# Half projection units behind the expert rows, the convolution a batch late, and an eleventh row slot lent by the residual buffers

## The diff under test

Batches 5, 9, 13, 14 and 15 of tile 0 do one projection half behind the row products; VectorE's convolution and gating product (the "mixer") of a batch's halves run in the next batch; at batch 16 the branch products go behind the rows, and the wait for the convolution moves from the residual's product to them. The two residual buffers x1, together as large as one row, serve as an eleventh slot for rows 11 to 47 of tile 0 and 17 to 59 of tile 1; the residuals are loaded after that. The buffer of the pair's gate sigmoids moves by 512 elements.

```diff
+SPARE = RING + WIDE
+LENT = ((11, 48), (SEL + 17, SEL + 60))
+JOINS = {LENT[0][0]: (SPARE,), LENT[1][0]: (SPARE,), (TILES - 2) * SEL + RING: tuple(range(RING, RING + WIDE))}
+RESIDUAL_AT, PAIR_RESIDUAL_AT = 13, 17
...
+        free = list(JOINS.get(r, ())) + free
+        slot = free.pop(0)
+        if slot == SPARE and not any(a <= r < z for a, z in LENT):
+            slot = free.pop(0)
         places.append((slot, laps.get(slot, 0), held.get(slot)))
         held[slot], laps[slot] = r, laps.get(slot, 0) + 1
+        free.append(slot)
...
-        sgm = front[:, 5632:6656].rearrange("p (k n) -> p k n", k=2)
+        sgm = front[:, 5120:6144].rearrange("p (k n) -> p k n", k=2)
...
+            if slot == SPARE:
+                return x1[:].rearrange("p t n -> p (t n)")
...
             batch()
+            before.get("proj", nothing)(f, late)
...
+        LATE = {5: ((5, 1),), 9: HALVES[9], 13: HALVES[13], 14: ((10, 1),), 15: ((11, 1),)}
...
+                halves = tuple(half for half in HALVES.get(b, ()) if half not in late)
...
                     before.get("gate units", nothing)(1, GATES[b])
-                    before.get("gates", nothing)(1, GATES[b])
+                    if b > PRIME_AT:
+                        before.get("gates", nothing)(1, GATES[b])
...
+                after.get("mixer", nothing)(1, HALVES.get(b - 1, ()))
+                if b == PRIME_AT:
+                    before.get("gates", nothing)(1, GATES[b])
...
+                if b == RESIDUAL_AT:
+                    after.get("second residual", nothing)()
...
-                    if b == 3:
+                    if b == PAIR_RESIDUAL_AT:
                         after.get("residual", nothing)()
...
+                if SEL * j + at == LENT[0][0]:
+                    pool.wait_ge(v_done, 1)
+                elif SEL * j + at == LENT[1][0]:
+                    pool.wait_ge(out_stored, 16)
+                    pool.wait_ge(v_done, by_pe_before(NBATCH) + 1)
...
+            def load_second():
+                eng.wait_ge(*used(last_lent(0)))
+                load_residual(1)
...
             def load_pair():
-                eng.wait_ge(out_stored, 16)
+                eng.wait_ge(*used(last_lent(1)))
                 load_residual(2)
-                eng.wait_ge(v_done, by_pe_before(NBATCH) + 1)
                 load_residual(3)
...
-                eng.wait_ge(conv_done, 2 * min(f + 1, 2))
...
+                if d == 0:
+                    eng.wait_ge(conv_done, 2 * (f + 1))
```

More of the change, by code:

```diff
@@ L63, with last_lent @@
 PAIR_AT = NORM_AT + 1
+SPARE = RING + WIDE
+LENT = ((11, 48), (SEL + 17, SEL + 60))
+JOINS = {LENT[0][0]: (SPARE,), LENT[1][0]: (SPARE,), (TILES - 2) * SEL + RING: tuple(range(RING, RING + WIDE))}
+RESIDUAL_AT, PAIR_RESIDUAL_AT = 13, 17
 def row_places():
-    held, laps, places = {}, {}, []
+    free, held, laps, places = list(range(RING)), {}, {}, []
     for r in range(TILES * SEL):
[L70 to L76, removed]
+        free = list(JOINS.get(r, ())) + free
+        slot = free.pop(0)
+        if slot == SPARE and not any(a <= r < z for a, z in LENT):
+            slot = free.pop(0)
         places.append((slot, laps.get(slot, 0), held.get(slot)))
         held[slot], laps[slot] = r, laps.get(slot, 0) + 1
+        free.append(slot)
     return places
 PLACES = row_places()
+def last_lent(i):
+    return max(r for r in range(*LENT[i]) if PLACES[r][0] == SPARE)
 def parts_of(n):
@@ L228, in hybrid_block @@
         idx_ready = sem("idx_ready")
-        row_in = [sem(f"row_in{i}") for i in range(RING + WIDE)]
+        row_in = [sem(f"row_in{i}") for i in range(RING + WIDE + 1)]
         arg_ready = sem("arg_ready")
@@ L275, in row_of, with used @@
             slot = PLACES[r][0]
+            if slot == SPARE:
+                return x1[:].rearrange("p t n -> p (t n)")
             return rows[:, slot, :] if slot < RING else front[:, 2 * D * (slot - RING):2 * D * (slot - RING + 1)]
+        def used(r):
+            n, s = r // BATCH, r % BATCH
+            if s < BATCH - by_dve(n):
+                return v_done, by_pe_before(n) + s + 1
+            return acc_done, by_dve_before(n) + s - (BATCH - by_dve(n)) + 1
         def query_bank(f, h):
@@ L318, in nothing, with attention @@
             pass
-        def attention(n, units, f, before, after, batch):
+        def attention(n, units, f, before, after, batch, late=()):
             stages = [(h,) if 0 <= h < SB_HEADS else () for h in (n, n - 1, n - 2)]
@@ L325, in attention @@
             batch()
+            before.get("proj", nothing)(f, late)
             for phase, part in (("values", stages[2]), ("sums", stages[1]), ("logits", stages[0]),
-                                ("weights", stages[1]), ("proj", units)):
+                                ("weights", stages[1]), ("proj", units + late)):
                 after.get(phase, nothing)(f, part)
@@ L398, in step @@
             if j == 0 and b < PAIR_AT:
-                halves = HALVES.get(b, ())
+                late = LATE.get(b, ())
+                halves = tuple(half for half in HALVES.get(b, ()) if half not in late)
                 if b == PRIME_AT:
@@ L411, in step @@
                 if 6 <= b < PRIME_AT:
-                    attention(b - 6, halves, 1, before, after, one_batch)
+                    attention(b - 6, halves, 1, before, after, one_batch, late)
                 else:
@@ L415, in step @@
                     one_batch()
-                    after.get("proj", nothing)(1, halves)
+                    before.get("proj", nothing)(1, late)
+                    after.get("proj", nothing)(1, halves + late)
+                after.get("mixer", nothing)(1, HALVES.get(b - 1, ()))
+                if b == PRIME_AT:
+                    before.get("gates", nothing)(1, GATES[b])
                 if b in GATES:
@@ L554, in gather @@
                 slot, _, held = PLACES[SEL * j + at]
-                if slot >= RING and held is None:
-                    pool.wait_ge(om_mm, 4)
[L557 to L562, removed]
+                if SEL * j + at == LENT[0][0]:
[3 more added lines that the diff above has]
+                    pool.wait_ge(v_done, by_pe_before(NBATCH) + 1)
+                elif slot >= RING and held is None:
+                    pool.wait_ge(om_mm, 4)
+                if held is not None:
+                    pool.wait_ge(*used(held))
                 nc.gpsimd.indirect_dma_start(
@@ L607, in head_scale @@
                 rsqrt_mean(rstd[:, 0:n], rstd[:, 0:n], pf[:, 0, 0:n], -1.0 / D).then_inc(rstd_ready, 1)
-                load_residual(g)
+                if g == 0:
+                    load_residual(0)
             def load_residual(f):
                 eng.dma_start(x1[:, f % 2, :], x[P * f:P * (f + 1), :]).then_inc(res_in, 16)
+            def load_second():
+                eng.wait_ge(*used(last_lent(0)))
+                load_residual(1)
             def load_pair():
-                eng.wait_ge(out_stored, 16)
+                eng.wait_ge(*used(last_lent(1)))
                 load_residual(2)
-                eng.wait_ge(v_done, by_pe_before(NBATCH) + 1)
                 load_residual(3)
@@ L798, in _ @@
                            "values": attended, "gate units": gates, "root": root, "norm": norm, "query": query,
-                           "residual": load_pair, "pair gates": pair_gates, "pair out": pair_out,
+                           "second residual": load_second, "residual": load_pair, "pair gates": pair_gates, "pair out": pair_out,
                            "pair root": pair_root, "pair norm": pair_norm, "scores": scores,
@@ L818, in head, with first_mixer, mixer @@
                                              op0=ALU.mult, op1=ALU.mult).then_inc(h_ready, 1)
-            def proj(g, halves):
+            def first_mixer(g, halves):
+                if g == 0:
+                    mixer(g, halves)
+            def mixer(g, halves):
                 for u, half in halves:
@@ L1048, in _ @@
                     before={"norm": norm, "pair norm": pair_norm},
-                    after={"head": head, "proj": proj, "logits": attn, "sums": sums, "weights": weights_of,
-                           "gates": gates, "topk": topk, "tile": scale_out, "end": last,
+                    after={"head": head, "proj": first_mixer, "mixer": mixer, "logits": attn, "sums": sums,
+                           "weights": weights_of, "gates": gates, "topk": topk, "tile": scale_out, "end": last,
                            "pair branches": pair_branches})
```

## What the kernel has to compute

```python
h = rmsnorm(h_res, norm1_g)
proj = h @ w_in                               # b_a, c_a, u_a, q, k, v, gate_a, gate_b
y_a = (b_a * causal_dwconv(c_a * u_a, conv_w)) @ w_branch_a
y_b = stick_breaking_attention(q, k, v) @ w_branch_b
mixed = sigmoid(gate_a) * y_a + sigmoid(gate_b) * y_b
h_res = h_res + mixed @ w_out
h2 = rmsnorm(h_res, norm2_g)
...                                           # peer_layer: top 16 of product keys per head, then
u = u_tab[ib]
act = gelu(einsum('td,ted->te', hb, u))
y = einsum('te,ted->td', gb * act, v_tab[ib])
...
out = rmsnorm(h_res + y, final_g)
```

## The kernel as it stood

| | before |
|---|---|
| time, median of 3 | 1682.89 us |
| profiled execution, own time | 1681.62 us |
| its span | 1679.9 us |
| TensorE / VectorE / GpSimd / ScalarE busy | 1496.2 / 1214.9 / 641.1 / 341.3 us |
| bytes moved by DMA, mean rate | 647.17 MB, 385 GB/s |
| chain that ended last: TensorE / DMA / VectorE | 51% / 27% / 15% |
| mean granted TensorE clock | 0.962 |

### Its profile

One profiled execution on the slowest core, in us unless ns is written; L12 is line 12 of the kernel. 1 busy time (PEld: TensorE's weight loads), 2 busy tenths in 40 slices (PEclk: granted clock), 3 DMA queues, 4 the chain that ended last, 5 costly groups with the idle time before them and its releaser, 6 DMA issues.

```text
span 1679.9 us, 17617 instructions
## 1 busy us (share of the span) xinstructions
PE 1496.2 (89%) x5944; PEld 919.0 (55%) x5944; DVE 1214.9 (72%) x3435; ACT 341.3 (20%) x978; POOL 641.1 (38%) x520
## 2 busy tenths in 40 slices
PE   8998899999998899999989998988997787777877
PEld 7887576666665566677767544444453333333322
DVE  0311787987657988997888777777777777777775
ACT  1312112221112334332111212111111111111111
POOL 0000333433433444433433345455454545555540
PEclk9999999999999999999999999999999988999999
DMA  8557899989999999999999999999999999999994
GB/s 302 176 187 276 362 410 379 396 342 360 418 420 420 417 372 390 419 376 414 422 421 421 414 416 422 420 421 421 421 420 421 421 404 422 421 421 421 416 411 195
DMA packets 91739, 647.17 MB, mean 385 GB/s; under 512 B 10240, under 2 KB 12288, under 8 KB 13696
## 3 DMA queue, kind: packets, MB, share of 16 engines
q0 software_dynamic: 73728, 536.90, 77.7%
q1 hardware_dynamic: 15584, 103.37, 15.7%
q10 hardware_dynamic: 2336, 5.77, 0.9%
HBM read 643.90 MB, written 2.10 MB: 385 GB/s over the span
## 4 chain that ended last, share of the span: by engine, by line
PE 51%; DMA 27%; DVE 15%; ACT 3%; POOL 3%; issue 2%; DVEq 0%; ACTq 0%; POOLq 0%
PE py L1317 21%; DMA rows<-table,idx 20%; PE pf L1103 6%; DMA front<-table,idx 6%; DVE rows L983 6%; PE px L1281 3%; PE pf L1222 3%; PE pf L1172 3%; PE pf L1095 2%; PE px L1252 2%; POOL rows L563 2%; PE pf L1183 1%; PE pf L1275 1%; PE pf L1236 1%; PE px L1203 1%
## 5 line engine op out<-in xcount | busy, mean ns | idle before, releaser
L563 POOL DMA_INDIRECT rows<-table,idx x440 | 546.9, 1243 | 915.7 <-PE py L1317 616.2
L1317 PE MATMUL py<-rows,diag 128*128 128x512 f32 x1412 | 670.5, 627 | 113.6 <-ACT diag L581 113.5
L1317 PEld LDWEIGHTS py<-rows,diag 128*128 128x128 f32 x1412 | 275.9, 200 | 468.9 <-issue 310.8
L983 DVE CUSTOM_DVE_ANT_0 rows<-rows,h 128x1024 f32<-128x1024 f32 x348 | 411.3, 1222 | 86.4 <-DMA rows<-table,idx 85.1
L581 ACT ACTIVATE g_exp<-g_arg 128x4 f32<-128x4 f32 (+1 forms) x130 | 26.7, 205 | 886.0 <-DVE g_arg L995 886.0
L1317 PE MATMUL py<-front,diag 128*128 128x512 f32 x288 | 140.5, 640 | 30.3 <-ACT diag L581 30.3
L581 ACT ACTIVATE diag<-ident,coef 128x128 f32<-128x128 f32 x425 | 138.4, 391 | 84.3 <-DVE coef L999 83.0
L1103 PE MATMUL pf<-front,wring 128*128 128x144 f32 (+1 forms) x640 | 148.0, 389 | 2.5 <-DVE front L817 2.5
L983 DVE CUSTOM_DVE_ANT_0 rows<-rows,front 128x1024 f32<-128x1024 f32 x92 | 110.1, 1222 | 35.4 <-DMA rows<-table,idx 35.1
L563 POOL DMA_INDIRECT front<-table,idx x72 | 93.1, 1293 | 86.1 <-PE py L1317 51.1
L1103 PEld LDWEIGHTS pf<-front,wring 128*128 128x128 f32 x640 | 99.6, 190 | 44.1 <-issue 3.7
(11 more groups left out here) (166 smaller groups left out, 1489.7 us busy)
## 6 DMA issues: line engine op xcount, KB each, us to landing
wring<-weights SPq DMA_DIRECT2D x96, 1024.0 KB, 8.9
rows<-table,idx POOLq DMA_INDIRECT x440, 16.4
x<-x ACTq DMA_DIRECT2D x4, 512.0 KB, 8.4
front<-xT ACTq DMA_DIRECT2D x1, 1536.0 KB, 7.9
front<-table,idx POOLq DMA_INDIRECT x72, 21.0
sk_sb<-sk SPq DMA_DIRECT2D x1, 1024.0 KB, 18.5
out<-h ACTq DMA_DIRECT2D x2, 512.0 KB, 8.4
front<-xT SPq DMA_DIRECT2D x1, 576.0 KB, 4.4
```

Of the source, the lines that this page charges most:

```text
L563: nc.gpsimd.indirect_dma_start(out=row_of(SEL * j + at), out_offset=None, in_=table, in_offset=bass.IndirectOffsetOnAxis(ap=idx[:, j % 2, ...
L983: ins = dve.tensor_tensor_reduce(out=row[:, 0:D], in0=row[:, 0:D], in1=h2_of(j), scale=1.0, scalar=0.0, op0=ALU.mult, op1=ALU.add, accum_o ...
L1317: ins = mm(py[:, 512 * half:512 * half + 512], diag[:, BATCH * u + s, :], row[:, D + 512 * half:D + 512 * half + 512], start=False, stop=F ...
```

## On the chip

Change in run time: -0.23%.

| | before | after |
|---|---|---|
| time, median (20 runs each) | 1682.45 us | 1678.77 us |
| lowest to highest | 1679.03 to 1685.83 us | 1673.66 to 1682.52 us |
| ratio, 95% interval | | 0.9977 [0.9969, 0.9984] |
| span of the profiled execution | 1679.9 us | 1677.4 us |
| TensorE / VectorE busy | 1496.2 / 1214.9 us | 1492.4 / 1214.0 us |

What follows compares the result with a forecast made beforehand. The prediction took row transfers at about 421 GB/s as the bound, except in one long stretch where TensorE is full. Earlier release 5 us plus eleventh slot 2 us made 7 us off 1682.9: 1676 us, between 1666 and 1686.

Steps and rivals of the forecast that it cites:

- TensorE bounds the first tile's stage: From 240 to 420 us TensorE is full and gathers wait for it to free row slots; about 22 us of transfer missing.
- its projection halves keep the row slots: A batch's row products, 3.60 us, stand behind 9.19 us of projection; half of that moves behind the rows.
- batch 17 can't come earlier than TensorE's sum of work: TensorE stays full up to about 480 us and loses no work, so its sum of work holds batch 17.
- the shift is made once: Rows are freed about 5 us earlier where the stage turns from TensorE to the transfers, not 5 us in each batch.
- half a batch's projection is about 5 us: Half of the 9.19 us of projection ahead of a batch's rows moves behind them, freeing rows about 5 us earlier.
- these 5 us stay to the end: Behind the turn TensorE and VectorE wait for rows again, so the 5 us won there last to the kernel's end.
- the slot wins 2 us at the second tile's hole: The eleventh slot's one row, 2.5 us of transfer, covers part of the 4 us lost at 740 us: 2 us won.
- convolution and sigmoids cost and give nothing of size: VectorE's convolution a batch late and the moved sigmoids cost and give nothing that could be sized.
- The way to the other side: Second tile: lent-slot gather waits for tile 0's store, some 12 us lost against 5 won, 1690 us; slower by over 0.2%: 0.13.

## Looking back

### Why the prediction was right in direction and high in size

The forecast was 1676 us, 7 us faster, between 1666 and 1686; measured are 1678.77 us against 1682.45, 3.7 us faster (ratio 0.9977, 95% interval 0.9969 to 0.9984). The direction held, with a gain barely over 0.2%; the sum was nearly twice too large. That the range held says little, as it reached beyond the time of the kernel before.

- **That TensorE bounds the first tile's stage, and that its projection halves keep the row slots: right.** Rows move at 421 GB/s where nothing holds them up; the shortfall of a stretch is the time that the bytes missing against this rate would take. From 240 to 480 us it was 22.4 us before and 18.1 us after, with TensorE at 58 to 60 of 60 us in each of the four stretches. With 10.6 us of projection products taken from TensorE there, the shortfall went to 14.1 us and the time to 1672.81 us (0.9943 of the kernel before). With the new order alone, without the eleventh slot, the kernel took 1679.39 us against 1682.33 (0.998, interval 0.9969 to 0.9992), with a shortfall of 18.2 us: **the main cause of the gain is the order of TensorE's work, which frees the rows of batches 13 to 16 some 5 to 8 us earlier.** VectorE's convolution a batch late was part of that run; TensorE had no idle time from 380 to 430 us before the change, so the row products of batches 14 to 16 waited for TensorE's own work and not for VectorE.
- **That batch 17 can't come earlier than TensorE's sum of work: right; that the shift is made once: only in part.** Batch 15 ended 6.3 us earlier, batches 17 to 20 0.5 us earlier (both less the 0.1 us by which batch 0 differed). But batches 5 and 9, whose half moved too, also ended 5.2 and 5.0 us earlier, and the batches right behind them, 6 and 10, 1.4 and 0.3 us later than before. The same lead was won at three places and given back at each.
- **That half a batch's projection is about 5 us: right, from a row cut short.** The 9.19 us of 28 products is what a window from 385 us shows of a group that began at 383.27 us; the whole group has 32 products and takes 10.59 us, and its half took 5.32 to 5.43 us.
- **That "these 5 us stay to the end": this step failed.** Of the lead of 6.3 us at batch 15, 0.5 us was left at batches 17 to 20. The prediction drew the conclusion from the earlier release and not from the batch that it had itself fixed: once batch 17 is where it was, the gathers that wait for its slots are where they were too (438.19 against 438.62 us), and GpSimd's wait ahead of them grew from 5.13 to 10.76 us. Only what the transfers did in between is kept. The hole in the transfers at 370 us shrank (177 to 274 GB/s); those at 390 and 410 us (312 and 351) moved to 400 and 420 us and stayed nearly as deep (340 and 364). In time the order alone brought 2.9 us, with an interval of 1.3 to 5.2 us.
- **That the slot wins 2 us at the second tile's hole: wrong, it is nothing that shows.** The hole at 740 us stayed at 246 GB/s (251 before). With the loan in the second tile taken away the kernel took 1676.89 us (0.9969, interval 0.9956 to 0.9982), no slower than the change. The slot alone, with the old order, gave 0.9992 (interval 0.998 to 1.0003). The prediction priced the slot as one row's transfer, but the first gather behind the gap between two releases by TensorE waited 12.79 us before and 12.80 us after. That a further slot only lets such a hole begin one row later is the likely reason; no run separates it.
- **That convolution and sigmoids cost and give nothing of size:** nothing in the runs speaks against it. The sigmoids' move was part of the kernel with the slot alone (0.9992); the convolution was not moved alone.
- **The way to the other side, a gather behind the store of tile 0 that costs 12 us: it did not occur, by a small margin.** The first gather into the lent slot there (last line below) started at 646.49 us, 0.30 us behind the one before it. The store of tile 0 was issued at 633.2 us and took 11.8 us to land, so by these figures it was done about 1.5 us earlier. From 560 to 660 us no gather waited longer than 7.0 us, and where the wait was long TensorE was what it waited for.

The first gather behind the hole of the second tile, before the change and after it (start, length, instruction, idle before it), and the first gather into the lent slot there:

```profile
748.15 0.94 POOL L563 DMA_INDIRECT rows<-table,idx  x1 [12.79 <-PE py L1317]
```

```profile
745.60 0.94 POOL L592 DMA_INDIRECT rows<-table,idx  x1 [12.80 <-PE py L1356]
```

```profile
646.49 1.81 POOL L592 DMA_INDIRECT x<-table,idx  x1 [0.30 <-issue]
```

The gather behind the hole comes 2.6 us earlier because the whole tile does, and its wait is the same.

Open stays whether the loan in the first tile adds anything to the order: with order and loan in that tile 0.9969, with the order alone 0.998, and the intervals overlap. The shortfalls can't settle it: the change and the kernel without the second loan do the same work from 240 to 480 us, and gave 18.1 and 15.5 us. VectorE's wait of 9.6 us for the branch products, which the change made, left TensorE idle for 0.37 us in the profiled execution; a kernel without any such wait was not run.

### What to carry to other kernels

Where one engine frees the buffers and is full, putting its other work behind the release is worth one shift at each place, and the shift is kept only as far as the transfers fill it before the next release that the engine's sum of work holds fixed. Price it by what the transfers can do until then, their shortfall in the stage, and not by the time that a release moved; one trace gives that shortfall to within a few microseconds (18.1 and 15.5 us for the same work here). One more buffer in a ring did not shorten the hole behind the longest gap between two releases (12.79 and 12.80 us), so look at that gap and at who makes it. When a full engine gets less to do, look at what it waits for next: here 10.6 us less work moved the batches behind it by 4.2 us.

### What the runs showed of the hardware

A short wait can cost TensorE more than itself. In the kernel with 10.6 us of projection products taken out, 2.84 us of idle time ahead of batch 15 were followed by row products at 6.77 us instead of 3.60. Its stretches of 2 us there show the granted clock at 0.50, the lower of its two levels, 1.2 GHz:

```profile
396.00:398.00 2.00, 0.54 (x1) 0.50 (x2) 1.62 (x5) 1.17 (x4) 0.00 (x0) 0.71 1.03 430
398.00:400.00 2.00, 2.00 (x3) 0.68 (x2) 1.96 (x4) 0.00 (x0) 0.00 (x0) 0.50 1.01 418
```

It does not happen each time. Ahead of batch 13 TensorE is idle for 1.99 us both in the change and in the kernel without the loan in the second tile, which do the same work there. In the first the clock fell and the 8 row products took 5.12 us; in the second it stayed and they took 3.70 us. The stretch is, in the first and in the second:

```profile
370.00:372.00 2.00, 2.00 (x4) 0.82 (x3) 1.97 (x4) 1.23 (x3) 0.00 (x0) 0.50 0.94 397
```

```profile
370.00:372.00 2.00, 2.00 (x6) 0.95 (x5) 1.93 (x5) 0.77 (x2) 0.94 (x1) 1.00 0.63 266
```

In the profiled execution of the change a longer wait stands at 854 us:

```profile
854.00:856.00 2.00, 0.00 (x0) 0.00 (x0) 0.58 (x1) 0.00 (x0) 0.00 (x0) 1.00 1.00 414
...
858.00:860.00 2.00, 1.34 (x2) 0.83 (x3) 1.92 (x3) 1.76 (x4) 0.00 (x0) 0.50 1.00 418
...
864.00:866.00 2.00, 2.00 (x9) 1.44 (x8) 1.40 (x3) 0.00 (x0) 1.35 (x2) 1.00 1.00 418
```

TensorE did nothing from 854 to 858 us; the granted clock fell to 0.50 and was back at 1.00 in the stretch from 864 us. The kernel before has the same wait at 856 us, shorter, with one stretch of 2 us at 0.50. Single executions of one kernel differ by several microseconds (1673.66 to 1682.52 us here), and over the 20 executions of the change time and mean granted clock go together (correlation -0.57; 0.966 in the fastest, 0.955 in the slowest). Such drops are therefore likely a part of that spread, and a lead of 3 us can't be followed through one trace to the end. The two levels are those that the Trainium skill states in "TensorE: Matmul & The Clock Gate", section "Part 1: The HAM clock gate"; the rows agree.
